# Product-key routes in smaller pieces, places found by xor and minimum, and three norms made among the last tile's rows

**Profile.** One profiled execution on the slowest core, in us unless ns is written; L12 is line 12 of the kernel. 1 busy time (PEld: TensorE's weight loads), 2 busy tenths in 40 slices (PEclk: granted clock), 3 DMA queues, 4 the chain that ended last, 5 costly groups with the idle time before them and its releaser, 6 DMA issues.

```text
span 3471.6 us, 27972 instructions
## 1 busy us (share of the span) xinstructions
PE 2843.3 (82%) x7720; PEld 1267.0 (36%) x7720; DVE 2041.5 (59%) x4494; ACT 1216.9 (35%) x3704; POOL 1160.0 (33%) x1047
## 2 busy tenths in 40 slices
PE   7899988778778877777798998896777777777776
PEld 3476444323223322222245764442332233222222
DVE  1463775777755865444414647668686567655444
ACT  1254343233333333333312533332333433333333
POOL 1100244344543453333311003443444434433332
PEclk9999999899999999999999999997999999999999
DMA  4210599889999999999922116998999999999997
GB/s 171 79 49 31 201 404 419 341 343 421 421 421 421 420 421 421 421 421 421 382 110 79 49 37 256 413 415 310 378 421 421 421 421 419 421 422 421 421 421 314
DMA packets 166280, 1145.98 MB, mean 330 GB/s; under 512 B 21360, under 2 KB 21872, under 8 KB 33520
## 3 DMA queue, kind: packets, MB, share of 16 engines
q0 software_dynamic: 147456, 1073.81, 75.4%
q1 hardware_dynamic: 18672, 70.40, 5.3%
HBM read 1142.03 MB, written 2.10 MB: 330 GB/s over the span
## 4 chain that ended last, share of the span: by engine, by line
DMA 46%; PE 31%; DVE 14%; ACT 4%; issue 2%; DVEq 1%; SPq 1%; POOL 1%; ACTq 0%; POOLq 0%
DMA WB<-in_peer_uv_dram,SH 23%; DMA HT<-in_peer_uv_dram,SH 15%; PE BK L746 12%; PE BK L494 5%; DMA QK<-in_peer_uv_dram,SH 5%; DVE WB L1418 3%; PE BK L590 3%; DMA SH<-in_peer_uv_dram,SH 3%; PE BK L569 3%; PE BK L628 2%; PE BK L646 2%; ACT SH L951 1%; DVE HT L1418 1%; PE BK L577 1%; ACT SH L945 1%
## 5 line engine op out<-in xcount | busy, mean ns | idle before, releaser
L746 PE MATMUL BK<-WB,SH 128*128 128x512 f32 x2032 | 1026.8, 637 | 317.0 <-ACT SH L951 316.1
L454 POOL DMA_INDIRECT WB<-in_peer_uv_dram,SH x556 | 599.2, 1078 | 1448.5 <-PE BK L746 773.9
L1418 DVE CUSTOM_DVE_ANT_0 WB<-WB,H 128x1024 f32<-128x1024 f32 x556 | 676.3, 1222 | 453.1 <-DMA WB<-in_peer_uv_dram,SH 453.0
L939 ACT ACTIVATE SH<-SH 128x1 f32<-128x1 f32 x1024 | 207.5, 203 | 1607.5 <-DVE SH L1418 1606.9
L746 PEld LDWEIGHTS BK<-WB,SH 128*128 128x128 f32 x2032 | 370.3, 197 | 941.9 <-ACT SH L951 638.0
L746 PE MATMUL BK<-HT,SH 128*128 128x512 f32 x768 | 376.3, 614 | 83.0 <-ACT SH L951 80.2
L951 ACT ACTIVATE SH<-ID,SH 128x128 f32<-128x128 f32 x976 | 391.7, 401 | 31.9
L1418 DVE CUSTOM_DVE_ANT_0 HT<-HT,H 128x1024 f32<-128x1024 f32 x192 | 235.3, 1226 | 223.6 <-DMA HT<-in_peer_uv_dram,SH 223.6
L746 PE MATMUL BK<-SH 128*128 128x512 f32 x552 | 276.8, 625 | 81.3 <-ACT SH L951 81.3
L945 ACT ACTIVATE SH<-SH 128x1 f32<-128x1 f32 x1024 | 301.5, 294 | 33.9
L746 PE MATMUL BK<-QK,SH 128*128 128x512 f32 x552 | 272.5, 617 | 49.8 <-ACT SH L951 49.5
(11 more groups left out here) (152 smaller groups left out, 2499.1 us busy)
## 6 DMA issues: line engine op xcount, KB each, us to landing
WB<-in_w_q_dram SPq DMA_DIRECT2D x56, 512.0 KB, 7.7
WB<-in_w_in_dram SPq DMA_DIRECT2D x8, 1952.0 KB, 9.5
WB<-in_peer_uv_dram,SH POOLq DMA_INDIRECT x556, 14.7
QRY<-in_w_out_dram SPq DMA_DIRECT2D x2, 4096.0 KB, 12.8
QRY<-in_masks_dram SPq DMA_DIRECT2D x4, 1024.0 KB, 16.6
HT<-in_peer_uv_dram,SH POOLq DMA_INDIRECT x192, 15.3
SH<-in_peer_uv_dram,SH POOLq DMA_INDIRECT x138, 15.3
QK<-in_peer_uv_dram,SH POOLq DMA_INDIRECT x138, 15.3
```

The lines of the kernel that those rows point to most:

```text
L454: nc.gpsimd.indirect_dma_start(out=RING[RING_AT[n]], out_offset=None, in_=table, in_offset=bass.IndirectOffsetOnAxis(ap=IDX[t % 2][:, s:s ...
L746: ins = nc.tensor.matmul(YV[t % 2][:, b, :], DIAG[:, PE_ROWS[n] % NDIAG, :], RING[RING_AT[n]][:, D + b * 512:D + (b + 1) * 512], start=(s ...
L939: nc.scalar.activation(AGELU[:, s:s + 1], ADOT[:, s:s + 1], ACT.Gelu).then_inc(gelu_done, 1)
L1418: v.tensor_tensor_reduce(out=u, in0=u, in1=H[:, t, :], scale=1.0, scalar=0.0, op0=ALU.mult, op1=ALU.add, accum_out=ADOT[:, s:s + 1])\
```

**Old kernel.**

| | before |
|---|---|
| time, median of 3 runs | 3475.5 us (3473.97 to 3478.01) |
| the profiled execution: its time, its span | 3473.44 us, 3471.6 us |
| TensorE busy | 2843.3 us (82%) |
| VectorE busy | 2041.5 us (59%) |
| ScalarE busy | 1216.9 us (35%) |
| DMA moved | 1145.98 MB, mean 330 GB/s |
| of it by indirect DMA (the rows) | 1073.81 MB |
| chain of waits that ended last, by engine | DMA 46%, PE 31%, DVE 14%, ACT 4% |

**Reference program.**

```python
def rms_norm(x, g):
    y = x * lax.rsqrt(jnp.mean(x * x, axis=-1, keepdims=True) + EPS)
    return y * g

def peer_ffn(h, w_q, sub_keys, u_tab, v_tab):
    qry = (hf @ w_q).reshape(t, PEER_HEADS, 2, PEER_DK // 2)
    sc = jnp.einsum('thcd,hcnd->thcn', qry, sub_keys)
    s1, i1 = lax.top_k(sc[:, :, 0], PEER_TOPK)          # 16 of 128
    s2, i2 = lax.top_k(sc[:, :, 1], PEER_TOPK)
    cand = (s1[..., :, None] + s2[..., None, :]).reshape(t, PEER_HEADS, 256)
    cidx = (i1[..., :, None] * PEER_KEYS + i2[..., None, :]).reshape(t, PEER_HEADS, 256)
    best, sel = lax.top_k(cand, PEER_TOPK)              # 16 of 256
    eidx = jnp.take_along_axis(cidx, sel, axis=-1)
    gate = jax.nn.softmax(best, axis=-1)
    a = gelu(einsum('chkd,cd->chk', u_tab[eidx], x))
    return einsum('chk,chkd->cd', gate * a, v_tab[eidx])

for l in range(2):
    h = rms_norm(x, g_mix[l])
    z = h @ w_in[l]
    x = x + concat(rms_norm(o_a), ..., rms_norm(o_d)) @ w_out[l]
    x = x + peer_ffn(rms_norm(x, g_ffn[l]), peer_w_q[l], peer_sub_keys[l], peer_u[l], peer_v[l])
return rms_norm(x, g_final)
```

**Patch.** It does six things. (1) The experts' numbers: before, the position in the 256 sums was cast to float and compared with 0 to 15 (one pass over 16x16 elements a head), the result multiplied by the index list (second pass) and added up (third pass), for each of the two halves. Now the list's place times 128 is or-ed into each index beforehand, one pass xors that with the wanted place times 128, and a minimum takes the element whose place bits vanish. (2) Tile 0's route: the lists of heads 2 and 3 are found ahead of row 0, the other steps stand at rows 3 to 20; the gates of the first two heads come ahead of row 0 instead of at row 2. (3) Tile 1's route is made in two halves of four heads, at rows 78 to 95 of tile 0 and at every second row from row 111 of tile 0 to row 19 of tile 1, each with its own scores, `idx_ready`, exponents and gates. (4) The output projection's parts 4 and 5 no longer stand ahead of row 0; parts 4 to 7 go in pairs of matmuls behind every second row up to row 31, and the norms of tiles 1 to 3 stand at correspondingly later rows; the 64 query parts stand behind rows 43 to 106 instead of 22 to 85, and VectorE adds every third row of 42 to 113 instead of 24 to 95. (5) The routes of tiles 2 and 3 begin at row 26 instead of row 10 of the tile before. (6) The squares, roots and norms of tiles 0 to 2 for the next layer, or for the final norm, are made among rows 12 to 23 of tile 3; only tile 3's stays behind the last row.

The diff, with its context lines cut:

```diff
@@ -51,8 +51,11 @@
 QB = HC // NQ0
-ROUTES = NT + 1
 EARLY = QB // 2
+HALF = PH // 2
+ROUTES, SCORES = NT + 2, NT + 3
+ROUTE_OF = {0: 0, EARLY * TOPK: 1, SLOTS: 2, SLOTS + HALF * TOPK: 3, 2 * SLOTS: 4, 3 * SLOTS: 5}
+QRY_AT = 43
@@ -71,7 +74,7 @@
-    return 24 <= n < 96 and n % 3 == 0
+    return 42 <= n < 114 and n % 3 == 0
@@ -93,8 +96,8 @@
 OUT_STEPS = [("out", 0), ("out", 1), ("hT2", 0), ("hT2", 1), ("out", 2), ("q0", 0), ("q0T", 0), ("q0", 1), ("q0", 2),
-             ("q0T", 1), ("q0", 3), ("q0T", 2), ("out", 3), ("q0T", 3), ("out", 4), ("out", 5), ("hT2", 2), ("hT2", 3),
-             ("out", 6), ("out", 7), ("hT2", 4), ("hT2", 5), ("hT2", 6), ("hT2", 7)]
+             ("q0T", 1), ("q0", 3), ("q0T", 2), ("out", 3), ("q0T", 3), ("out", 4), ("hT2", 2), ("hT2", 3), ("out", 5),
+             ("out", 6), ("hT2", 4), ("hT2", 5), ("out", 7), ("hT2", 6), ("hT2", 7)]
@@ -270,15 +272,14 @@
         I12 = shared(HC * TOPK).bitcast(U32).rearrange("p (a k) -> p a k", a=HC)
-        I12F = shared(HC * TOPK).rearrange("p (a k) -> p a k", a=HC)
+        I12P = shared(HC * TOPK).bitcast(U32).rearrange("p (a k) -> p a k", a=HC)
         work = [shared(HC * PK), shared(HC * PK)]
...
         SUMS = work[1].rearrange("p (h n) -> p h n", h=PH)
-        ONE = [w.rearrange("p (h k a) -> p h k a", h=PH, k=TOPK) for w in work]
+        ONE = [w.bitcast(U32).rearrange("p (h k a) -> p h k a", h=PH, k=TOPK) for w in work]
         BEST = shared(SLOTS).rearrange("p (h k) -> p h k", h=PH)
...
         PAB = shared(2 * SLOTS).bitcast(U32).rearrange("p (c h k) -> p c h k", c=2, h=PH)
-        PABF = shared(2 * SLOTS).rearrange("p (c h k) -> p c h k", c=2, h=PH)
         ISEL = shared(2 * SLOTS).rearrange("p (c h k) -> p c h k", c=2, h=PH)
@@ -422,7 +423,7 @@
                                     pattern=[[-1, P]], channel_multiplier=1).then_inc(ident_done, 1)
-            nc.gpsimd.iota(IOTI[:], [[1, TOPK]], base=0, channel_multiplier=0).then_inc(iota_done, 1)
+            nc.gpsimd.iota(PLACE[:], [[PK, TOPK]], base=0, channel_multiplier=0).then_inc(iota_done, 1)
             pool.wait_ge(ld_const, 16 * 6)
@@ -445,10 +446,8 @@
                     t, s = n // SLOTS, n % SLOTS
-                    if s == 0:
-                        pool.wait_ge(idx_ready, l * ROUTES + (t + 2 if t else 1))
-                    if n == EARLY * TOPK:
-                        pool.wait_ge(idx_ready, l * ROUTES + 2)
+                    if n in ROUTE_OF:
+                        pool.wait_ge(idx_ready, l * ROUTES + ROUTE_OF[n] + 1)
                     if ROW_BEFORE[n] is not None:
@@ -480,6 +479,7 @@
+                pe.wait_ge(v_taken, l * NT)
                 for kind, i in NORM_STEPS:
@@ -630,12 +630,12 @@
-                def key_scores(lists, src, last=True):
+                def key_scores(lists, src, turned=0):
                     for a in lists:
-                        ins = nc.tensor.matmul(SC[:, a, :], src[:, a, :], SUBK[:, a, :], start=True, stop=True)
-                    if last:
-                        ins.then_inc(sc_full, 1)
+                        ins = nc.tensor.matmul(SC[:, (a + turned) % HC, :], src[:, a, :], SUBK[:, a, :],
+                                               start=True, stop=True)
+                    ins.then_inc(sc_full, 1)
@@ -667,35 +667,37 @@
-                def next_scores(t, part):
...
-                    if part == 0:
-                        pe.wait_ge(sc_used, l * ROUTES + t + 1)
-                        if t == 1:
-                            freed(pe, l, ("qry", HC - 2))
-                            freed(pe, l, ("qry", HC - 1))
-                    key_scores(range(4 * part, 4 * part + 4), QRY[:, :, t * P:(t + 1) * P], part == 3)
+                def next_scores(t, n, first, last):
...
+                    pe.wait_ge(sc_used, l * SCORES + max(2, n - 1 if n < 5 else n))
+                    if t == 1:
+                        freed(pe, l, ("qry", last - 2))
+                        freed(pe, l, ("qry", last - 1))
+                    key_scores([(i + HC - QB) % HC for i in range(first, last)], QRY[:, :, t * P:(t + 1) * P], QB)
...
                     if t == 0:
-                        if s == 2:
+                        if s < 32 and s % 2:
+                            k = s // 2 % 4 * 2
+                            out_part(4 + s // 8, k, k + 2)
+                        elif s == 8:
                             norm_turned("hT2", 1, NT + 2)
-                        elif 3 <= s < 11:
-                            out_part(6 + (s - 3) // 4, 2 * ((s - 3) % 4), 2 * ((s - 3) % 4) + 2)
-                        elif s == 12:
+                        elif s == 24:
                             norm_turned("hT2", 2, NT + 3)
-                        elif s == 20:
+                        elif s == 40:
                             norm_turned("hT2", 3, NT + 4)
-                        elif 22 <= s < 86:
-                            if s == 22:
+                        if QRY_AT <= s < QRY_AT + 4 * HC:
+                            if s == QRY_AT:
                                 freed(pe, l, ("hT2", 2 * NT - 2))
                                 freed(pe, l, ("hT2", 2 * NT - 1))
-                            queries_part((s - 22) // 4, (s - 22) % 4)
-                        elif 88 <= s < 92:
-                            next_scores(1, s - 88)
-                    elif t + 1 < NT and 2 <= s < 6:
-                        next_scores(t + 1, s - 2)
+                            queries_part((s - QRY_AT) // 4, (s - QRY_AT) % 4)
+                        if s == QRY_AT + 2 * HC + 1:
+                            next_scores(1, 3, 0, HC // 2)
+                        elif s == QRY_AT + 4 * HC + 1:
+                            next_scores(1, 4, HC // 2, HC)
+                    elif t + 1 < NT and s == 20:
+                        next_scores(t + 1, t + 4, 0, HC)
@@ -723,15 +725,16 @@
                 first_queries_turned(1)
+                freed(pe, l, ("out", 1))
+                freed(pe, l, ("q0T", 1))
+                key_scores(range(QB, 2 * QB), QST)
                 first_queries(3)
...
                 freed(pe, l, ("q0T", 3))
-                key_scores(range(QB, HC), QST)
-                for i in (4, 5):
-                    out_part(i, 0, KD)
+                key_scores(range(2 * QB, HC), QST)
                 for t in range(NT):
@@ -778,9 +781,10 @@
                 for t in range(NT):
-                    act.wait_ge(ld_x[t], 16)
-                    squares(t)
-                    root(l, t, 1, t)
+                    if l == 0 or t == NT - 1:
+                        act.wait_ge(ld_x[t], 16)
+                        squares(t)
+                        root(l, t, 1, t)
                     if 1 <= t < NT - 1:
@@ -893,31 +897,39 @@
                             root(l, ROOT_2 + 1, 1, 1)
-                        elif s == 3:
+                        elif s == 9:
                             norm_out("hT2", 1)
-                        elif s == 7:
+                        elif s == 19:
                             freed(act, l, ("out", 5))
                             squares(2)
-                        elif s == 8:
+                        elif s == 20:
                             root(l, ROOT_2 + 2, 1, 2)
-                        elif s == 13:
+                        elif s == 22:
+                            exponents(1, EARLY, PH)
+                        elif s == 25:
                             norm_out("hT2", 2)
-                        elif s == 14:
+                        elif s == 35:
                             freed(act, l, ("out", 7))
...
                             squares(3)
-                        elif s == 15:
+                        elif s == 36:
                             root(l, ROOT_2 + 3, 1, 3)
-                        elif s == 21:
+                        elif s == 41:
                             norm_out("hT2", 3)
-                        elif s == 25:
-                            exponents(1, EARLY, PH)
-                        elif 26 <= s < 90 and s % 4 == 2:
-                            query_out((s - 26) // 4)
-                        elif s == 116:
-                            exponents(2)
-                    elif t + 1 < NT and s == 96:
-                        exponents(t + 2)
+                        if QRY_AT + 4 <= s < QRY_AT + 4 + 4 * HC and (s - QRY_AT) % 4 == 0:
+                            query_out((s - QRY_AT - 4) // 4)
+                        elif s == 96:
+                            exponents(2, 0, HALF)
+                    elif t == 1 and s == 20:
+                        exponents(3, HALF, PH)
+                    elif t + 1 < NT and s == 104:
+                        exponents(t + 3)
+                    elif t == NT - 1 and 12 <= s < 12 + t:
+                        act.wait_ge(v_taken, l * NT + s - 11)
+                        squares(s - 12)
+                    elif t == NT - 1 and s == 18:
+                        for i in range(t):
```

(172 more changed lines are left out.)

**After the run.** New time over old: 0.9833, so faster.

The changed kernel takes 3418.3 us (median of 4 runs, 3413.14 to 3420.65) against 3475.4 us of the kernel before (4 runs, 3473.97 to 3478.01). The ratio is 0.9833, with a 95% interval of 0.9816 to 0.985: faster by 57 us, or 1.7%. The span of the profiled execution went from 3471.6 to 3418.9 us, so the two executions that the traces show lie 52.7 us apart.

The account below looks back on a forecast made before the run. The prediction took DMA, at 421 GB/s, to bound the kernel once rows flow. Gains of 48 at tile 1's route, 18 at the first rows and 6 at the norms sum to 72: 3475.5 - 72 = 3403 us, range 3385 to 3432.

Parts of the forecast that it names:

- the start of the rows: First rows of each layer: gates first and an output part behind every second row gain 9 us a layer, 18 in all.
- the dip at tile 1's route: Last rows of tile 0, VectorE full, DMA at 163, 337 and 241 GB/s: gain 24 us a layer, 48 in all.
- the wait of 12.08 us: First rows: GpSimd waits 12.08 us for the first slot, because output parts 4 and 5 stand ahead of row 0.
- The spacing of 3.4 us: First rows: issues 3.4 us apart, because the next output parts stand behind every row.
- a loss of 6: Last rows of tile 0: some 6 us a layer stay lost, as the route's first half still meets VectorE's row adds.
- The end: End of the kernel: with only tile 3's norm left, the last norm starts near 3461, not 3467.28, a gain of 6 us.
- The start of layer 1: Layer 1's start: TensorE can begin some 4 us earlier, but VectorE's copy of z waits for attention loads: gain 0.
- The rival that was named: All through tile 0, TensorE and VectorE wait for each other, costing 0.3 us a row: some 3490 us; slower has chance 0.03.

**Why the prediction was right, and where it was wrong.**

The forecast was 3403 us, in a range of 3385 to 3432, and faster with 0.94; the kernel took 3418.3 us against 3475.4. The direction and the range held, and the sum of 72 us was 15 us too much. That it was no more was luck: the start of the rows gave 21 us more than forecast and the dip at tile 1's route 31 us less, and these two misses cancelled in part. If only a change beyond 2% is called faster, the 1.7% is "same", which had a chance of 0.03; the 0.94 stood on the oversized dip.

The main cause of the gain is TensorE's order at the first rows of each layer's expert stage. Before, it ran two parts of the output projection for 13.90 us ahead of row 0, stood idle at the transposes of tile 1's norm behind row 2, and ran two more parts behind rows 3 to 10, while the ring of six slots stood full and GpSimd waited 19.22 and 12.08 us for a free one. With the projection, its residual adds and the transposes of tile 1's norm put back as they were and all else changed, the kernel took 3449.4 us, so 31 of the 57 us are this. The arithmetic in two passes instead of three is worth 13.7 us: with it alone undone the kernel took 3432.0 us. The rest, about 12 us by subtraction, was not isolated. A kernel with tile 1's route in one piece behind the queries took 3454.7 us, so in the changed order the cut of the route is worth 36 us. That is more than the rest, so these numbers are no shares of one sum; a likely reason, not tested, is that the queries stand later than before and leave an uncut route fewer rows.

- The start of the rows, forecast at 9 us a layer: right in its place and its engine, mis-sized by half, and one cause was read wrongly. Rows 0 to 24 became shorter by 20.0 and 19.2 us. The forecast called the wait of 12.08 us the one for the first slot and left out that of 19.22 us, which stands just ahead of it in the same timeline and is the one behind the two parts of 13.90 us. The 12.08 us came from TensorE standing idle for 4.24 and 3.13 us behind row 2, at the transposes of tile 1's norm, whose banks VectorE freed only with residual adds behind its dot products of rows 6 and 7. With the two parts alone put back ahead of row 0, the kernel lost 14 us; with the later parts, their residual adds and the transposes put back too, 31 us. The spacing of 3.4 us was read rightly.
- The dip at tile 1's route, forecast at 24 us a layer: the step that failed. From row 24 of tile 0 to row 32 of tile 1 the gain was 6.8 us in layer 0 (392.9 to 386.1) and 9.9 in layer 1 (389.7 to 379.8). The forecast reckoned that half the work, with half of it spread into tile 1, would leave a loss of 6, and had no term for the wait for the scores. VectorE first stood 6.15 us waiting for the first half's scores, with a row of its own to add behind that wait, so that GpSimd waited up to 11.5 us for this row's slot; then it was full, 19.39 and 19.13 of 20 us, with its own row adds of 1.28 us and 18 steps of the route. Spreading the steps mends only the second: with those 18 steps at every second row, rows 77 to 96 became shorter by only 4.7 and 4.6 us, to 58.0 and 56.9, and DMA stayed at 352 to 390 GB/s with VectorE down to 15.61 of 20 us. Without any step of a route or wait for scores in these rows they took 54.9 and 54.5 us, where 19 rows at the pace of tile 3 (317.4 us for 127) are 47.5. These 7 us are DMA's own: it ran full, at 418 GB/s, and 2.62 of its 22.96 MB were query weights, 6.3 us' worth. So with these loads there, 54.9 us is the least that the rows can take. From row 24 to row 96 the changed kernel stands 14.5 and 12.2 us above a kernel without that work in these rows; spreading the steps gave back 5.9 and 3.1 of it, and the wait ahead of row 77 holds 5.1 in each layer, as VectorE asks for the scores right behind the row behind which TensorE makes them. The rest of the loss in these rows was not taken apart.
- The end, forecast at 6 us: the mechanism was right, the balance missed. From the last dot product to the end the kernel took 13.21 us in place of 19.75, which is 6.5. But the stores of tiles 0 to 2 went along with their norms, out of the idle end into rows for which DMA is full, and that took back 3.6 us (320.9 in place of 317.3 for tile 3 of layer 1).
- The start of layer 1, forecast at 0: it cost 4.6 us. As forecast, VectorE's copy waited for the attention loads all the same. So TensorE, whose first transposes came 4.5 us earlier behind the last dot product, stood idle for 7.55 us instead of 0.92 and went on at a granted clock of 0.80 over the next 10 us. The input projection behind it ended 124.2 us after that dot product, against 121.9 before and 122.2 with the norms put back: 2 us lost. In the five other kernels with the early norms it ended at 123.6 to 125.3 us. The rest of the 4.6 us is lost in the attention stage behind it, which the kernel with the norms put back lost too (358.9 against 356.3 us from layer to layer): there three windows of 20 us have a granted clock of 0.99, 0.67 and 0.83 in the changed kernel and 0.96, 0.70 and 0.83 with the norms put back, against 0.91, 0.75 and 1.00 before. Why isn't settled. Together with the stores, the early norms brought 3 us or nothing: without them the kernel took 3421.0 us.

The lines behind the fourth point, from TensorE's timeline of the changed kernel and from its windows:

```profile
1740.21 60.28 PE L494 MATMUL BK<-WB,HT 128*128 128x488 f32 x142 [7.55 <-DVE SH L981]
```
```profile
1730.00:1740.00 10.00, 2.66 (x13) 1.49 (x11) 0.58 (x2) 1.07 (x2) 0.00 (x0) 0.86 0.75 278
1740.00:1750.00 10.00, 9.79 (x20) 4.51 (x20) 0.15 (x1) 0.56 (x1) 0.00 (x0) 0.80 0.00 0
1750.00:1760.00 10.00, 10.00 (x26) 4.74 (x25) 0.67 (x1) 0.00 (x0) 3.56 (x2) 1.00 0.36 117
```

At full clock a window of 10 us holds 26 of these matmuls, in the one after the wait it holds 20. A granted clock of 0.80 is a mean of the two levels, 1.2 and 2.4 GHz, over the window. The Trainium skill (TensorE: Matmul & The Clock Gate, "Part 1: The HAM clock gate") says that the lower clock is the state of an idle array and that activity lifts it; the trace agrees, with the fall behind 7.55 us of idle time.

The rival that was named, engines waiting for each other all through tile 0 and 3490 us, did not come about. (Its price doesn't follow from its terms either: 0.3 us a row over the 256 rows of the two tiles is 77 us, which less the 24 of the other gains is 53, and 3490 is 15 above the kernel before.) Rows 24 to 76 took 0.6 us more and 2.5 less than before. One such wait is there all the same, VectorE's for the scores ahead of row 77, with 5.1 us in each layer.

**What to carry to other kernels.**

Where a ring feeds a DMA-bound stage, look for the first use of its first slot: 13.90 us of other work ahead of it cost 7 us of every layer here even after the rows behind it were relieved, and the longest wait of the stage may stand just ahead of the one that catches the eye. A release named by a trace is worth following one step further: behind GpSimd's wait for TensorE stood TensorE's own wait for VectorE. When work moves from an idle end into a full stage, list what its completion sets off, as stores, and charge those to the full stage. Spreading a burst over more rows gives back only what that one engine took; price the next limit of the same rows before booking the whole dip. Look at how soon one engine asks for what another makes: asked for right behind the row that made them, the scores cost a wait of 6.15 us; with one more row between, 0.63 us in the changed kernel and 4.08 in the kernel before.

**What the runs showed of the hardware that wasn't expected.**

Starting TensorE 4.5 us earlier and then letting it wait 7.55 us was worse than starting it later with a wait of 0.92 us: the granted clock was 0.80 of full over the next 10 us, and the projection ended at 124.2 us instead of 121.9. In all six kernels with that early start it ended at 123.6 us or later, in the two without it at 122.2 or earlier. And an xor of 128x1024 32-bit integers, whose operands are both read with broadcast patterns, takes VectorE 1.22 us, as a float compare or multiply of this size does (1.23 us); the minimum of 1024 integers with a float result takes the 1.22 us of the float sum.
